# Five more places for the weight stream of a conditioned decoder block on eight cores

### Which function is being tuned?

```python
silu_c = jax.nn.silu(c)
mod = silu_c @ w_ada[l] + b_ada[l]                       # 2048 x 12288
sh1, sc1, g1, sh2, sc2, g2 = jnp.split(mod, 6, axis=-1)
h = modulate(rms_norm(x, norm1_w[l]), sh1, sc1)
proj = h @ w_in[l]                                       # 2048 x 7168
rq, rk, rv, rg, dq, dk, dv = jnp.split(proj, split_pts, axis=-1)
...
y_ret = retention_chunkwise(rq_h, rk_h, rv_h, log_gamma)
...
y_dif = diff_attention(dq_h, dk_h, dv_h, lam)
...
mixed = jnp.concatenate([y_ret, y_dif], axis=-1).astype(x.dtype) @ w_out[l]
x = x + g1[:, None, :] * mixed
h2 = modulate(rms_norm(x, norm2_w[l]), sh2, sc2)
mlp = jnp.square(jax.nn.relu(h2 @ w_mlp1[l])) @ w_mlp2[l]
x = x + g2[:, None, :] * mlp
return rms_norm(x, final_norm_w)
```

### Which lines change?

Five more places are made. One lies over the queries of the differential attention (with `prob` and the place that `head_sq` had); it is open once the last of that attention's turned probabilities is there (before, it opened with the head outputs, after out chunk 8). Four lie over the first half of `h`, whose first tiles are last read by the chunks 0 and 1 of the last unit; each of these four takes one chunk only, as the tail's tiles come to lie there afterwards. `head_sq` is written over `prob` or the spent mask. The tail's tiles that are written before the out projection (`late_hi`, `x_own`, `y_turned`, `y_pk`) move to the second half of `h`. The load of the second decay table moves from ahead of the third chunk of "rv1" to ahead of out chunk 0, that of `x_own` from out chunk 8 to out chunk 12. The simulation that deals out the places gets other durations, so that chunks of all stages can get other places. The order of the stream, modulation chunks included, stays; the guards on the length of `a` have no effect with it.

```diff
-LATE_PLACES = (("rv1", 3), ("out", 1), ("out", 1), ("out", 8), ("out", 8))
+SILU_PLACE = RING
+KEY_PLACE, VALUE_PLACE, Y_PLACE, DIF_PLACE = (SILU_PLACE + 1 + n for n in range(4))
+H_PLACES = tuple(range(LATE_RING, LATE_RING + 4))
+PLACES = LATE_RING + len(H_PLACES)
+H_PLACE_UNIT = {place: ("rv1", n // 2) for n, place in enumerate(H_PLACES)}
+OPENED = {("rv0", 0): (DIF_PLACE,), ("rv1", 0): H_PLACES[:2], ("rv1", 1): H_PLACES[2:],
+          ("out", 1): (KEY_PLACE, VALUE_PLACE), ("out", 8): (Y_PLACE,)}
 
 def ring_places():
-    took = {"first": 3.6, "dq0": 1.0, "out": 0.8, "up": 0.8, "down": 0.8}
-    free, before, used = [0.0] * RING, [None] * LATE_RING, [0] * LATE_RING
+    never = 1.0e9
+    free, before, used = [0.0] * RING + [never] * (PLACES - RING), [None] * PLACES, [0] * PLACES
     at, stood, last = [], [], []
     landed = tensor = vector = 0.0
     for s, (stage, i) in enumerate(STREAM):
...
-        landed = max(landed + 1.0, free[place])
+        landed = max(landed + 3.1, free[place] + 6.0)
         if stage == "mod":
-            vector = free[place] = max(vector, landed) + 0.8
-        elif stage in OWN_UNITS[1:]:
-            free[place] = max(tensor - 2.0, landed + 1.5)
+            vector = max(vector, landed) + 2.5
+            free[place] = vector
+            if i == N_MOD - 1:
+                free[SILU_PLACE] = vector
         else:
-            tensor = free[place] = max(tensor, landed + 1.5) + took.get(stage, 4.6)
+            vector = max(vector, landed) + 2.3
+            if stage in OWN_UNITS[1:]:
+                free[place] = max(tensor - 7.0, landed + 6.5)
+            else:
+                took = 11.5 if stage == "first" else 12.5 if stage == "rv1" else 16.5 if stage in UNITS[len(OWN_UNITS):] else 2.5
+                tensor = free[place] = max(tensor, landed + 4.5) + took
         before[place], used[place] = s, used[place] + 1
-        free += [tensor] * LATE_PLACES.count((stage, i))
+        if place in H_PLACES:
+            free[place] = never
+        for opened in OPENED.get((stage, i), ()):
+            free[opened] = tensor
     return at, stood, last
...
+        h_ring = sb("h_ring", [P128, len(H_PLACES), CHUNK], F32, h_places_at)
...
+        h_ring_lo = sb("h_ring_lo", [P128, len(H_PLACES), CHUNK], F32R, h_places_at)
...
+        def head_sq(group):
+            return (prob if group == 0 else mask)[0:OWN, 0:GW]
...
                 elif SLOT[s] == SILU_PLACE:
                     sp.wait_ge(dot_done, N_MOD)
-                elif SLOT[s] > SILU_PLACE:
+                elif SLOT[s] == DIF_PLACE:
+                    sp.wait_ge(prob_turned, NDIF)
+                elif SLOT[s] in H_PLACES:
+                    sp.wait_ge(chunk_done, done_of(*H_PLACE_UNIT[SLOT[s]]))
+                elif SLOT[s] in (KEY_PLACE, VALUE_PLACE):
                     sp.wait_ge(o_done, 4)
-                    if SLOT[s] > SILU_PLACE + 2:
-                        sp.wait_ge(y_flipped, 3)
+                elif SLOT[s] == Y_PLACE:
+                    sp.wait_ge(y_flipped, 3)
                 sp.dma_start(ring(s), stream[s]).then_inc(landed[SLOT[s]], 16)
...
-                if STREAM[s] == ("rv1", 2):
+                if STREAM[s] == ("out", 0):
                     sp.wait_ge(strips_ready, NDIF + GH)
                     sp.dma_start(decay_sb[:], decay[1]).then_inc(decay_landed, 16)
-                if STREAM[s] == ("out", 8):
+                if STREAM[s] == ("out", 12):
                     sp.wait_ge(chunk_done, UNIT_END["rv1"])
                     sp.dma_start(x_own[:], x_own_in).then_inc(x_own_landed, 16)
                 load(s)
```

More of the change, by code:

```diff
@@ L179 @@
 HI_SLOT, HI_FREED = hi_places()
-SILU_PLACE = RING
 BLOCK_TILES = 4
@@ L260, in block_kernel @@
         prob = sb("prob", [P128, TOK], F32, heads_phase)
-        head_sq = sb("head_sq", [OWN, GW], F32, heads_phase)
         heads_phase.close()
@@ L282, in block_kernel @@
         tail_phase = ExitStack()
-        late_hi = sb("late_hi", [P128, LATE_NHI - NHI, CHUNK], F32R, tail_phase)
+        mix_sb = sb("mix_sb", [P128, D], F32, tail_phase)
+        h2_pk = sb("h2_pk", [P128, KT, 2, OWN], F32R, tail_phase)
+        x1 = sb("x1", [P128, KT, OWN], F32, tail_phase)
+        wide = sb("wide", [P128, KT, OWN], F32, tail_phase)
+        up_sb = sb("up_sb", [P128, 2, GW], F32, tail_phase)
+        u_pk = sb("u_pk", [P128, 2, 4, 2, OWN], F32R, tail_phase)
         x_own = sb("x_own", [P128, KT, OWN], F32, tail_phase)
@@ L286, in block_kernel, with place @@
         y_pk = sb("y_pk", [P128, KT, 2, OWN], F32R, tail_phase)
[L287 to L291, removed]
+        late_hi = sb("late_hi", [P128, LATE_NHI - NHI, CHUNK], F32R, tail_phase)
         relu = sb("relu", [P128, 4, OWN], F32, tail_phase)
         usq = sb("usq", [P128, 4, OWN], F32, tail_phase)
-        u_pk = sb("u_pk", [P128, 2, 4, 2, OWN], F32R, tail_phase)
         tail_phase.close()
+        h_places_at = ExitStack()
+        h_ring = sb("h_ring", [P128, len(H_PLACES), CHUNK], F32, h_places_at)
+        h_places_at.close()
+        h_places_at = ExitStack()
+        h_ring_lo = sb("h_ring_lo", [P128, len(H_PLACES), CHUNK], F32R, h_places_at)
+        h_places_at.close()
         sb("h_region", [P128, KT, H_COLS])
-        def place(slot, early, late, last):
-            return early[:, slot] if slot < RING else last[:] if slot == SILU_PLACE else late[:, slot - SILU_PLACE - 1]
+        def place(slot, early, silu, late, over_h):
+            if slot < RING:
+                return early[:, slot]
+            return silu[:] if slot == SILU_PLACE else late[:, slot - KEY_PLACE] if slot < LATE_RING else over_h[:, slot - LATE_RING]
         def ring(s):
-            return place(SLOT[s], early_ring, late_ring, silu_ring)
+            return place(SLOT[s], early_ring, silu_ring, late_ring, h_ring)
         def w_lo(w):
-            return place(SLOT[S_AT[WEIGHTS[w]]], early_lo, late_lo, silu_lo)
+            return place(SLOT[S_AT[WEIGHTS[w]]], early_lo, silu_lo, late_lo, h_ring_lo)
         def w_hi(w):
@@ L313, in block_kernel @@
         MIX = [bank[4], bank[5], bank[7], bank[0]]
+        def head_sq(group):
+            return (prob if group == 0 else mask)[0:OWN, 0:GW]
         def ret_bank(r):
             return OWN_BANK if r >= GH and r % 2 == 1 else SCORES
-        landed = [sem(f"landed{i}") for i in range(LATE_RING)]
+        landed = [sem(f"landed{i}") for i in range(PLACES)]
         c_landed, vec_landed, const_landed, lam_landed = sem("c_landed"), sem("vec_landed"), sem("const_landed"), sem("lam_landed")
@@ L835, in square_heads @@
                 cols = group_columns(group)
-                nc.scalar.activation(head_sq[:], y[:, cols], ACT.Square, scale=1.0 / 16 if group < 2 else 1.0)\
+                nc.scalar.activation(head_sq(group), y[:, cols], ACT.Square, scale=1.0 / 16 if group < 2 else 1.0)\
                     .then_inc(head_sq_ready, 1)
@@ L1128, in head_variance @@
                 dve.wait_ge(head_sq_ready, group + 1)
-                nc.vector.reduce_sum(head_sum[:], heads_view(head_sq[:]), AX_X).then_inc(head_summed, 1)
+                nc.vector.reduce_sum(head_sum[:], heads_view(head_sq(group)), AX_X).then_inc(head_summed, 1)
                 dve.wait_ge(head_summed, group + 1)
@@ L1246, in value_unit @@
                         rest_w(own, j)
-                    if not dot_first:
+                    if not dot_first and len(a) > 0:
                         dot(a[0])
@@ L1255, in value_unit @@
                     rotate_key(GH * group + j)
-                    dot(a[1])
+                    if len(a) > 1:
+                        dot(a[1])
                     if j == 1:
```

### Where does the old version spend its time?

How to read it: one execution, slowest core, us unless ns; L and a number is a source line. 1 busy time by engine, 2 the same in 40 slices (tenths; PEclk the granted TensorE clock), 3 DMA queues, 4 the chain that set the end, 5 groups by cost and what they waited for, 6 DMA issues and landing times.

```text
span 1016.9 us, 9079 instructions; the slowest of 8 cores (999.4 to 1016.9 us)
## 1 busy us (share of the span) xinstructions
PE 847.6 (83%) x3520; PEld 654.9 (64%) x3520; DVE 794.4 (78%) x661; ACT 488.4 (48%) x420; POOL 42.8 (4%) x28
## 2 busy tenths in 40 slices
PE   2478798999989999999999887788877677776767
PEld 2367676777867877878778666656655455544546
DVE  3789888776888877967695597788877777777776
ACT  5122226323333324442232665677666666666664
POOL 0112220000010000100001010000000000000000
PEclk9988888888988989888988996999999999999997
DMA  9999999789899998879998699999999999999992
GB/s 286 309 340 332 340 338 337 246 270 340 267 320 338 338 341 281 299 261 296 328 321 315 213 327 343 342 329 336 344 344 332 342 341 330 343 345 343 333 344 114
DMA packets 45225, 319.93 MB, mean 315 GB/s; under 512 B 4992, under 2 KB 5376, under 8 KB 6656
## 3 DMA queue, kind: packets, MB, share of 16 engines
q1 hardware_dynamic: 44048, 316.69, 92.5%
q10 hardware_dynamic: 1136, 2.67, 0.9%
HBM read 318.82 MB, written 0.52 MB: 314 GB/s over the span
## 4 chain that ended last, share of the span: by engine, by line
issue 41%; PE 35%; DMA 10%; DVE 9%; ACT 4%; SPq 1%; DVEq 0%; POOLq 0%; POOL 0%; ACTq 0%
DMA early_ring<-stream 10%; PE bank L434 7%; PE bank L425 4%; PE bank L420 4%; PE bank L421 4%; DVE early_ring L1030 4%; PE bank L439 4%; PE bank L475 3%; DVE early_lo L1023 2%; PE bank L706 2%; ACT early_hi L792 2%; PE bank L532 2%; PE bank L658 1%; PE bank L495 1%; PE bank L517 1%
## 5 line engine op out<-in xcount | busy, mean ns | idle before, releaser
L1023 DVE TENSOR_TENSOR early_lo<-early_ring,early_hi 128x2048 fp32r<-128x2048 f32 x102 | 233.1, 2289 | 93.1 <-ACT early_hi L792 92.7
L792 ACT ACTIVATE early_hi<-early_ring 128x2048 fp32r<-128x2048 f32 x102 | 195.3, 1915 | 193.6 <-DMA early_ring<-stream 129.7
L1030 DVE CUSTOM_DVE_ANT_0 early_ring<-early_ring,silu_c,vec 128x2048 f32<-128x2048 f32 x96 | 224.0, 2346 | 4.5 <-DMA early_ring<-stream 4.5
L434 PE MATMUL bank<-early_hi,h 128*128 128x512 f32 x512 | 146.1, 433 | 32.1 <-ACT early_hi L792 29.3
L434 PEld LDWEIGHTS bank<-early_hi,h 128*128 128x128 f32 x512 | 106.1, 211 | 61.6 <-ACT early_hi L792 33.1
L420 PE MATMUL bank<-h,early_hi 128*128 128x512 f32 x224 | 97.6, 436 | 2.2 <-ACT v_tok L806 2.2
L1023 DVE TENSOR_TENSOR early_lo<-early_ring,late_hi 128x2048 fp32r<-128x2048 f32 x36 | 81.9, 2289 | 15.9 <-ACT late_hi L792 15.9
L421 PE MATMUL bank<-h,early_hi 128*128 128x512 f32 x224 | 93.3, 417 | 0.0
L1023 DVE TENSOR_TENSOR late_lo<-late_ring,late_hi 128x2048 fp32r<-128x2048 f32 x35 | 79.4, 2288 | 11.3 <-ACT late_hi L792 11.3
L439 PE MATMUL bank<-early_lo,h 128*128 128x512 f32 x256 | 74.6, 416 | 2.7 <-DVE early_lo L1023 2.7
L425 PE MATMUL bank<-h,early_lo 128*128 128x512 f32 x256 | 75.2, 419 | 1.9 <-DVE early_lo L1023 1.9
(11 more groups left out here) (171 smaller groups left out, 1122.0 us busy)
## 6 DMA issues: line engine op xcount, KB each, us to landing
early_ring<-stream SPq DMA_DIRECT2D x238, 1024.0 KB, 14.2
late_ring<-stream SPq DMA_DIRECT2D x46, 1024.0 KB, 28.7
silu_ring<-stream SPq DMA_DIRECT2D x12, 1024.0 KB, 28.2
x_sb<-x_t SPq DMA_DIRECT2D x4, 1024.0 KB, 14.9
silu_c<-c_row ACTq DMA_DIRECT2D x1, 1024.0 KB, 9.9
rot_sb<-rot ACTq DMA_DIRECT2D x1, 512.0 KB, 17.9
decay_sb<-decay ACTq DMA_DIRECT2D x1, 512.0 KB, 25.0
rot_sb<-rot SPq DMA_DIRECT2D x1, 512.0 KB, 14.7
```

The source lines that it names most:

```text
L434: pe.matmul(banks[tb][:], h[:, k, part + tb * P128:part + (tb + 1) * P128], hi[:, at:at + GW], start=k == 0 and part == H_HI, stop=False)
L792: nc.scalar.activation(w_hi(w), ring(s), ACT.Copy).then_inc(hi_ready, 1)
L1023: nc.vector.tensor_tensor(w_lo(w), ring(s), w_hi(w).bitcast(F32), ALU.subtract).then_inc(lo_ready, 1)
L1030: nc.vector.tensor_tensor_reduce(slot, slot, silu_c[:], 1.0, vec[:, V_B + a:V_B + a + 1], ALU.mult, ALU.add, mod[:, a:a + 1]).then_inc(dot ...
```

### How fast was the old version?

| | before |
|---|---|
| median of 3 executions | 1019.25 us (1016.15 to 1022.12) |
| the profiled execution: its own time, span of the slowest core | 1018.86 us, 1016.9 us |
| busy, share of the span: PE, DVE, ACT | 83%, 78%, 48% |
| DMA: bytes moved, mean rate over the span | 319.93 MB, 315 GB/s |

### Faster or slower?

Slower: a run takes 2.3% more time than it did.

The changed kernel took 1042.64 us (median of 4 executions, 1039.53 to 1046.83) beside 1020.1 us of the kernel before, run with it: ratio 1.0228, 95% interval 1.0178 to 1.0278. It is slower, and outside the forecast range. Ratios in this text are of executions with an undisturbed clock and not quotients of the medians: of the 13 executions of the kernel before that stand beside the experiments, two took 1040 and 1047 us with one die's granted clock at 0.80 to 0.83.

What follows compares the result with a forecast made beforehand. TensorE was taken to set the pace up to 563 us, the weight stream from mid out projection on. About 13 us of idle DMA less a 1.5 us stall took 11.5 us off 1019.25: 1007.7 us, range 1001 to 1015.

Steps and rivals of the forecast that it cites:

- everything up to 571 us: Compute before the first out matmuls: claimed to stay as it was, with TensorE setting the pace up to 563 us.
- the danger: Whole stream: places dealt anew, one freeing late starves TensorE before 563 us; three 6 us stalls, 1025 us; slower 0.08.
- hole from 450 to 475 us: DMA idle for 6.5 us there; the place over the spent queries was to take 3.1 us of it.
- Five chunks more in place at the end of the last unit: Before 571.11 us: five extra chunks, 15.4 us of transfer, four over h filling the 10.25 us hole in 550 to 575.
- Both terms of the sum: Whole kernel: about 13 us of idle DMA won, less a 1.5 us stall, 11.5 us off 1019.25.
- The 13 us won: Idle DMA before the out projection: 3.1 us of the first hole plus the second's 10.25, about 13 us vanish.
- The stall in the normalisation: Normalisation, ending at about 629 us: 12.5 MLP chunks landed by then against 12 places, one stall of about 1.5 us.

### Why was the prediction wrong?

**The outcome and its cause.** The forecast was 1007.7 us, faster by 1.1%; the kernel became slower by 2.28% (1.0178 to 1.0278). The main cause is the new durations in the simulation that deals out the places, not the places: with them, the place of a modulation chunk (one that a single VectorE dot product uses up) is due to be loaded again before that dot product can be done, and the whole queue waits. The new durations alone, on the old 12 places, made the kernel slower by 5.6%; all five places with the old durations made it faster by 0.7%. With one number of the changed kernel altered (the place of a modulation chunk expected free 8 us later) it was faster than the kernel before by 0.84%.

**The step that failed.** The forecast took it that everything up to 571 us, the first out matmuls, would stay as it was, since TensorE sets the pace there. TensorE sets the pace only as long as its chunks arrive, and the kernel before shows stretches where it did not set it:

```profile
125.00:150.00 25.00, 22.60 (x86) 18.11 (x85) 21.98 (x22) 6.96 (x8) 7.12 (x4) 0.85 1.00 337
...
300.00:325.00 25.00, 22.31 (x87) 17.99 (x88) 23.50 (x20) 7.84 (x10) 2.04 (x1) 0.87 1.00 336
```

There the DMA engines are busy all the time (share 1.00) and TensorE for 22.60 and 22.31 of 25 us. In the changed kernel the stream was 33.2 us late at the second out chunk, and the first out matmuls came 25.4 us later. The same prediction named the danger: places dealt out anew, loads issued in order, one that frees late holds back all behind it. It priced that at three stalls of 6 us (18 us on 1007.7 make 1025.7; it wrote 1025), gave slower a chance of 0.08, and did not look at what the new numbers choose. These choices can be read from the diff by asking which side of the simulation is the slower: in the units, which make keys and values, a step with three modulation chunks carries five chunks of 3.1 us, 15.5 us; a key or value chunk (a unit chunk) counted as 16.5 us is longer, so the simulated TensorE falls behind and holds the places of the unit chunks ever longer, while a modulation place counts as free 2.5 us after landing. The rule "take the place that is free first" then picks the freshest modulation place again and again, 2 to 5 loads later. With 15.0 us instead of 16.5, and nothing else altered, the loss was gone too (ratio 0.9949), so it takes both numbers to make it.

**What the simulation has wrong.** It lets VectorE take a modulation chunk as soon as it has landed and the chunks ahead of it in the stream are through. In the trace the dot products of the first two units end 10.9 and 10.8 us (medians, kernel before) after the chunk lands, as VectorE's program puts them behind the rest of a unit chunk, which waits for ScalarE and for that chunk's own load. With the place taken again four loads later, the load of one modulation chunk left SyncE 10.9 us after the place's last chunk had landed, with the queue run dry; it landed 8.5 us later than before, and the stream was 24.6 us late by the 73rd modulation chunk, before any extra place was in use. In 350 to 375 us the DMA engines were busy for 0.76 of the time instead of 1.00, and TensorE for 18.82 of 25 us instead of 25.00.

The kernel before has the same stall in small. Most of its hole from 450 to 475 us, which the forecast wanted to fill with an extra place, is the wait of one load whose place a modulation chunk had taken only 4 loads earlier. It went out at 452.5 us, as the dot product of the chunk that held the place before ended, 10.6 us after that chunk had landed:

```profile
450.09 2.34 DVE L1030 CUSTOM_DVE_ANT_0 early_ring<-early_ring,silu_c,vec 128x2048 f32<-128x2048 f32 x1
```

No chunk landed between 450.3 and 458.2 us. With the five places and the old durations no place of a modulation chunk in the units was taken again before the fifth load, and the idle DMA time from 400 to 475 us, by shares, was 1.5 and 5.25 us in two traces, against 11 and 10 us in two of the kernel before.

The Trainium skill's page "DMA: Bandwidth & Descriptors" says, in its section on the anatomy of one DMA on the gpsimd path, that a semaphore wait happens on the sequencer that issues, ahead of dispatch, and that the DMA engines only consume their queues. The trace agrees on SyncE's queue: while SyncE waited for one dot product, from 370.2 to 380.2 us, no later load went out, and the DMA share fell to 0.66 in 375 to 400 us.

**What was right, and by how much.** Five chunks more in place at the end of the last unit do fill the hole there: with the places and the old durations the DMA share is 0.99 to 1.00 from 525 to 575 us on two chips, where the kernel before on one of them had 0.84 and 0.82. Both terms of the sum were off. The 13 us won were too many: on the chip that has traces of both kernels, the first MLP chunk landed 7.8 us earlier with the places (584.3 against 592.1 us on the slowest cores, at a granted clock of 0.930 against 0.957; 577.2 against 585.0 as the medians over the eight cores). The stall in the normalisation, 1.5 us forecast, was too small: from the 9th to the 18th MLP chunk, nine loads take 27.7 and 28.0 us in two traces of the kernel before and 33.0 and 34.6 us in two of the kernel with the places, so 5 to 7 us were lost. The forecast counted chunks that don't fit, half a chunk too many; it left out that a load which waits for a place goes into an empty queue. The first such load went out at 614.7 us, when a place came free, and landed at 620.5, 5.8 us later, and the next two landed 4.4 and 3.3 us apart instead of 3.1. So nearly all of what the places win is given back 60 us later: at the 18th MLP chunk the medians over the eight cores are 636.9 us with the places and 637.4 without.

**What stays open.** With the places, the old durations save 0.5 to 0.9%, and single executions on another chip did not repeat it, so the saving of the places is shown on one chip only; there is no trace of the kernel before from that chip, so what the saving consists of is not shown. The new durations cost 5.6% on 12 places, but leave the changed kernel only 2.3% slower. Of the 32 us between the two losses (54.6 and 22.5 us), 14 are the difference of the kernel before between the two sets of runs (1020.1 and 1006.1 us) and 18 the difference of the two slow kernels. In their traces these are level at the 73rd modulation chunk (433.5 and 433.8 us), and the first out chunk lands at 590.9 us on 12 places and at 576.2 in the changed kernel, which uses its first extra place in between; that this place makes the difference was not tried.

### What carries over to other kernels?

A ring of buffers that is dealt out by a model is only as good as the model's time of release; when a change brings new model numbers along with new buffers, list for every load how many loads back its place was last in use, before and after, and price the shortest distances first. Where loads issue in order, prefer the place that has been idle longest over the one that the model frees first by a hair (a rule that no run here tried as such): from 350 to 400 us the three kernels that took a modulation chunk's place again 5 to 7 loads later had DMA shares of 0.98 to 1.00, the two that took it 2 to 5 loads later 0.62 to 0.79. And a prefetch must be followed to the next point at which all places are full, with the time to fill an empty queue counted in.

### What did the runs show of the hardware?

A load into an empty queue took 4.8 us at least from issue to landing in the changed kernel, and 5.8 us in the one followed above, while loads that follow each other land 3.1 us apart. By estimate from these numbers, one load in flight at a time would reach about half the rate (3.1 of 5.8).

The DMA share is not the rate. In one run (five places, old durations) the window from 450 to 475 us had a share of 0.99 at 305 GB/s, and that from 800 to 900 us a share of 1.00 at 340 GB/s. Idle time summed from shares can then overstate a gain: from 400 to 525 us this run had 9.25 us less of it than the kernel before on another chip, but moved only 1.2 MB more, 3.5 us at 340 GB/s. In the pair of traces from that other chip the two agree (5.25 us by shares; 1.95 MB, 5.7 us, by bytes).

The kernel before took 1020.1 us (median) in one set of runs and 1006.1 in another. The slowest core of a profile from the first set had a granted clock of 0.914, that of a profile from a third set (1000.97 us) 0.957, and the last unit ended near 563 and 550 us. Which part of the difference is the clock's was not tried.
